# Two units of four experts moved ahead of the last pairs and the loop, and the last W2 in quarter pieces

**Profile.** One profiled execution on the slowest core, in us unless ns is written; L12 is line 12 of the kernel. 1 busy time (PEld: TensorE's weight loads), 2 busy tenths in 40 slices (PEclk: granted clock), 3 DMA queues, 4 the chain that ended last, 5 costly groups with the idle time before them and its releaser, 6 DMA issues.

```text
span 1700.2 us, 19988 instructions
## 1 busy us (share of the span) xinstructions
PE 1534.6 (90%) x8226; PEld 899.7 (53%) x8226; DVE 511.6 (30%) x1413; ACT 257.2 (15%) x582; POOL 3.8 (0%) x6
## 2 busy tenths in 40 slices
PE   5999999989999999767579999999899999998566
PEld 3756788754445454333247567887645454443132
DVE  2378236333121211101033782363321211211101
ACT  2034222021000000000021342220210000000000
POOL 0000000000000000000000000000000000000000
PEclk8999999999999999988799999999999999998787
DMA  9853722948999997999998537229479999999995
GB/s 371 278 192 143 266 108 92 374 177 355 425 418 424 417 425 298 427 429 427 428 404 279 199 129 281 96 103 366 184 316 424 416 426 419 425 426 425 428 427 241
DMA packets 81864, 547.80 MB, mean 322 GB/s; under 512 B 12720, under 2 KB 15536, under 8 KB 50416
## 3 DMA queue, kind: packets, MB, share of 16 engines
q1 hardware_dynamic: 72656, 542.02, 78.6%
q10 hardware_dynamic: 9120, 4.53, 1.0%
HBM read 544.13 MB, written 2.40 MB: 321 GB/s over the span
## 4 chain that ended last, share of the span: by engine, by line
PE 80%; DMA 16%; DVE 2%; SPq 1%; ACT 1%; issue 1%; ACTq 0%; DVEq 0%
PE ps L843 20%; PE ps L665 18%; DMA arena<-exp_w_dram 12%; PE ps L867 10%; PE ps L626 7%; PE ps L813 5%; PE ps L879 4%; PE ps L632 3%; DMA ring<-exp_w_dram 2%; PE ps L535 2%; DMA ring<-ada_w_dram 1%; PE ps L821 1%; PE ps L602 1%; PE ps L597 1%; PE ps L563 1%; PE ps L852 1%
## 5 line engine op out<-in xcount | busy, mean ns | idle before, releaser
L843 PE MATMUL ps<-ring,arena 128*64 128x512 f32 (+1 forms) x1696 | 317.6, 619 | 48.3 <-DMA arena<-exp_w_dram 24.6
L867 PE MATMUL ps<-ring,arena 128*64 128x512 f32 (+1 forms) x864 | 176.6, 640 | 56.9 <-DMA arena<-exp_w_dram 32.9
L843 PEld LDWEIGHTS ps<-ring,arena 128*64 128x64 f32 (+1 forms) x1696 | 96.1, 127 | 249.1 <-issue 249.1
L665 PE MATMUL ps<-hT,ring 128*128 128x256 f32 x768 | 171.4, 379 | 0.0
L665 PEld LDWEIGHTS ps<-hT,ring 128*128 128x128 f32 x768 | 144.1, 190 | 19.4 <-issue 1.0
L665 PE MATMUL ps<-arena,ring 128*128 128x256 f32 x640 | 146.6, 380 | 2.9 <-ACT arena L1160 1.6
L867 PEld LDWEIGHTS ps<-ring,arena 128*64 128x64 f32 (+1 forms) x864 | 53.7, 132 | 175.6 <-issue 175.6
L843 PE MATMUL ps<-arena 128*64 128x512 f32 (+1 forms) x544 | 130.7, 637 | 12.1 <-DMA ring<-exp_w_dram 12.1
L665 PEld LDWEIGHTS ps<-arena,ring 128*128 128x128 f32 x640 | 118.8, 190 | 19.0 <-issue 2.7
L626 PE MATMUL ps<-ring,hT 128*128 128x512 f32 (+1 forms) x320 | 122.1, 544 | 1.9 <-DVE hT L1314 1.9
L813 PE MATMUL ps<-arena 128*128 128x128 f32 x864 | 103.4, 279 | 2.7 <-DVE arena L1676 2.7
(11 more groups left out here) (281 smaller groups left out, 1341.6 us busy)
## 6 DMA issues: line engine op xcount, KB each, us to landing
ring<-exp_w_dram SPq DMA_DIRECT2D x147, 2048.0 KB, 15.4
arena<-exp_w_dram SPq DMA_DIRECT2D x49, 2048.0 KB, 16.4
ring<-ada_w_dram SPq DMA_DIRECT2D x24, 2048.0 KB, 9.5
ring<-w_in_dram SPq DMA_DIRECT2D x12, 2048.0 KB, 16.2
ring<-w_merge_dram SPq DMA_DIRECT2D x12, 2048.0 KB, 9.2
ring<-w_out_dram SPq DMA_DIRECT2D x4, 2048.0 KB, 11.3
ring<-w_o_lru_dram SPq DMA_DIRECT2D x2, 2048.0 KB, 8.4
ring<-w_o_mla_dram SPq DMA_DIRECT2D x2, 2048.0 KB, 19.7
```

Of the source, the lines that this page charges most:

```text
L665: last = mm(out, slot[:, k, cols], src[:, k, :], start=k == 0, stop=k == nk - 1)
L843: last = mm(ps[c, h, :], xTg[:, 4 * part + k, c], weights[i][:, k, h * 512:(h + 1) * 512], start=False, stop=True, skip_group_check=True)
L867: last = mm(ps[c, 2 + h, :], actT[:, f, c], weights[i][:, f, h * 512:(h + 1) * 512], start=f == 0, stop=f == 3)
```

**Starting point.**

- time, median of 3: 1701.8 us (1699.95 to 1704.08)
- the profiled execution: 1702.03 us, span 1700.2 us, mean granted clock 0.954
- TensorE matmul busy: 1534.6 us (90%)
- VectorE busy, ScalarE busy: 511.6 us (30%), 257.2 us (15%)
- transfers: 547.80 MB, mean 322 GB/s
- expert weights: loads of 2 MB: 147 + 49
- the chain that ended last: PE 80%, DMA 16%, DVE 2%

**Computes.**

```python
def _moe(h, p):
    ...
    logits = (t @ p['router_w'] + p['router_b']).astype(jnp.float32)
    top_v, top_i = lax.top_k(logits, TOP_K)
    w_top = jax.nn.softmax(top_v, axis=-1)
    ...
    def expert(acc, e):
        w1, b1, w2, b2, ce = e
        gu = t @ w1 + b1
        gate = jnp.minimum(gu[:, :D_EXPERT], SWIGLU_LIMIT)
        up = jnp.clip(gu[:, D_EXPERT:], -SWIGLU_LIMIT, SWIGLU_LIMIT)
        act = (up + 1.0) * (gate * jax.nn.sigmoid(SWIGLU_ALPHA * gate))
        return acc + ce[:, None] * (act @ w2 + b2), None
```

**Modification.** The units at ranks 19 to 22 and 23 to 26 go in front of the pairs at 15 and 17. The looped unit is still the pair at 17, now number 11 instead of 9, and one unit of four is left behind the loop. Capacities by rank are as before. The four W2 parts of the last unit are loaded as sixteen pieces of 512 KB, first the first quarter (f = 0) of all four experts, then the second, and so on; the semaphore of the f-th buffer counts the four pieces of quarter f. The products go quarter by quarter over both halves of the columns, accumulating in the same banks.

```diff
 UNITS = (pair_at(0), pair_at(2), ((4, 96), (31, 32)), pair_at(5), pair_at(7), pair_at(9), pair_at(11), pair_at(13),
-         pair_at(15), pair_at(17), quad_at(19), quad_at(23), quad_at(27))
+         quad_at(19), quad_at(23), pair_at(15), pair_at(17), quad_at(27))
...
-LOOPED = 9
+LOOPED = 11
...
+LAST = range(len(PARTS) - 4, len(PARTS))
...
+            def load_last_pieces(experts):
+
+                for f in range(4):
+                    b = LAST[f] % BUFS
+                    signal = arr[b] if b < RING else more_arr[b - RING]
+                    for n, e in zip(LAST, experts):
+                        if f == 0:
+                            part_freed(n - BUFS)
+                        dst = ring[:, n % BUFS, :] if n % BUFS < RING else more[n % BUFS - RING]
+                        src = part_source(W2, e).rearrange("o (p k) n -> p (o k) n", p=P)
+                        sp_.dma_start(dst[:, f * D:(f + 1) * D], src[:, f, :]).then_inc(signal, 16)
...
-            for u in range(LOOPED + 1, NU + 1):
-                if u < NU:
-                    ids[u] = [expert_id(slice(t, t + 1)) for t, _ in UNITS[u]]
+            for u in range(LOOPED + 1, NU):
+                ids[u] = [expert_id(slice(t, t + 1)) for t, _ in UNITS[u]]
                 for n, (v, kind, i) in enumerate(PARTS):
                     if (v == u and kind < W2) or (v == u - 1 and kind == W2):
                         load_static(n, ids[v][i])
+            load_last_pieces(ids[NU - 1])
...
+            def last_products():
+
+                weights = [(ring[:, n % BUFS, :] if n % BUFS < RING else more[n % BUFS - RING]).rearrange(
+                    "p (k n) -> p k n", k=4) for n in LAST]
+                for f in range(4):
+                    b = LAST[f] % BUFS
+                    if b < RING:
+                        pe.wait_ge(*now(l, arr[b], 16 * (later_uses(b) + 1 + loads_before(LAST[f]) + 4)))
+                    else:
+                        pe.wait_ge(*now(l, more_arr[b - RING], 16 * (loads_before(LAST[f]) + 4)))
+                    for h in range(2):
+                        for i, c in tiles(NU - 1):
+                            last = mm(ps[c, 2 + h, :], actT[:, f, c], weights[i][:, f, h * 512:(h + 1) * 512],
+                                      start=f == 0, stop=f == 3)
+                        if f == 3:
+                            last.then_inc(g2_mm[h][l], 1)
...
-            w2_products(tiles(NU - 1), part_weights(NU - 1, W2))
+            last_products()
             scatter(units)
```

More of the change, by code:

```diff
@@ L103 @@
 assert len(PARTS) % BUFS == 0 and all(len(slots) == 2 for slots in LOOP_SLOTS)
+LAST = range(len(PARTS) - 4, len(PARTS))
+assert all(PARTS[n][:2] == (NU - 1, W2) for n in LAST)
 XT = N_EXP
@@ L114, in loads_before, with piece_counts @@
     return sum(m not in IN_LOOP for m in range(n % BUFS, n, BUFS))
+def piece_counts(s):
+    return 3 * sum(n % BUFS == s for n in LAST)
 def later_uses(s):
@@ L268, in build @@
         one_col = cst[:, C_ONE:C_ONE + 1]
-        arr = [sem(f"slot{s}_arrived", 16 * (later_uses(s) + 1 + loads_before(len(PARTS) + s))) for s in range(RING)]
-        more_arr = [sem(f"more{i}_arrived", 16 * loads_before(len(PARTS) + RING + i)) for i in range(2)]
+        arr = [sem(f"slot{s}_arrived", 16 * (later_uses(s) + 1 + loads_before(len(PARTS) + s) + piece_counts(s)))
+               for s in range(RING)]
+        more_arr = [sem(f"more{i}_arrived", 16 * (loads_before(len(PARTS) + RING + i) + piece_counts(RING + i)))
+                    for i in range(2)]
         ld_lruw = sem("lruw_in", 32)
```

**After the run.** The edit saved 0.63% of the run time.

The kernel with the change takes 1690.7 us (median of 5, 1688.0 to 1693.4) against 1701.8 us: ratio 0.9937, 95% interval 0.9925 to 0.995. That is 11.1 us gained where 23 were forecast, and 0.7 us above the range's upper end. The profiled execution took 1693.36 us, the longest of the five, so a difference of one or two microseconds between its rows and those of before is scatter.

The account below looks back on a forecast made before the run. Pairs were taken as bound by TensorE, units of four by transfers. Gains of 10.5 + 1.3 + 13 - 2, about 23 us, gave 1679 us, 8 in 10 between 1670 and 1690; faster by over 0.2% had 0.93.

Parts of the forecast that it names:

- 6.5 us gained at each layer's end: End of each layer: only a quarter of the last W2 product follows the last landing, 6.5 us gained, 13 together.
- less 1 us hidden in layer 0: End of layer 0: layer 1's first weights follow the last pieces and may hide 1 us of the gain.
- 2 to 3 us of idle queue in the loop: Layer 0's loop, extra unit: waits inside the loop should still leave 2 to 3 us of bubble.
- 10.5 for the extra unit: Layer 0's extra unit: 13.0 us of lost queue time, less the bubble left, about 10.5 us gained.
- The long dip of the extra unit: Layer 0 before the change: queue at 297 GB/s for 30 us, then 401 for 60, 13.0 us lost.
- The slow way out: Expert stage: clock 0.85 stays with five pair units, 26 us more, extra unit's gain lost, 1716 us; slower had chance 0.04.
- The 0.3 us for each pair behind the units of four: Both layers: the two pairs behind the units of four gain 0.3 us each and layer, 1.3 together.
- The 1 us taken off for smaller transfers: Layer ends: 1 us taken off the gain in case the smaller pieces cost bandwidth.

**Why the prediction got the direction right and the size wrong.**

The kernel went from 1701.8 to 1690.7 us; 1679 was forecast. The direction held, but the gain was half of the 23 us, mainly because the two halves of the change get in each other's way: the pieces (the last unit's W2 in sixteen loads of 512 KB) can only be queued when the last unit's W1 products have freed their buffers, and the new order leaves two W2 loads, not four, to cover that wait, while quarter by quarter only two pieces can follow them early. With the new order and whole W2 parts the kernel gained 7.8 us, with the pieces in the old order 7.1; together they gained 11.1 and not 14.9. With the eight pieces of the first two experts queued ahead of the others, and nothing else altered, the kernel took 1684.6 us: 6.1 us of the 11.7 that were missing.

- **Missing from the sum: the wait of the pieces.** No term stood for it. The buffers of the last unit's W2 are those of its own W1. In the old order four loads of the unit before, 8.4 MB or 19.6 us at 428 GB/s, lay in the queue during those products; in the new one there are two, and quarter by quarter only two pieces of 512 KB could follow them early, 5.2 MB or 12 us together. The queue fell to 334 GB/s in layer 0 and 304 in layer 1 for 10 us each. In layer 1 the last landing came 430.5 us behind the second unit's first W1 product, against 426.5 with whole parts in the same order. The products behind it also ran longer than they need, 3.33 us against 1.92, as they began at a granted clock of 0.50 behind 2.48 us of idle time. With the pieces of two experts queued first the traces have the last landing 1.8 us sooner in layer 1 (428.8) and 2.0 in layer 0 (30.3 us behind the start of the second half of the last unit's W1 products, against 32.3), and what follows it 1.4 and 1.6 us shorter: 6.8 us in the traces for the 6.1 in the medians.
- **6.5 us gained at each layer's end, less 1 us hidden in layer 0: right for the products of layer 1, wrong in layer 0.** This was the forecast of what the pieces bring. At the end of layer 1 the products behind the last landing fell from 9.70 to 3.33 us. In layer 0 the next layer's first weights, 8 MB, are queued behind the last pieces and need 19.6 us at 428 GB/s. Before the change that put their landing at about 879.5 us (an estimate from the last W2's at 859.88), and TensorE came to the last two of them at 880.18: little was left to win there. From the last landing to the modulation's transposes it took 26.13 us before and 24.72 after: 1.4 us, not 5.5. With those loads halved, and the pieces in the old order, that stretch took 18.55 us against 23.15 with them whole: the work of the engines had the gain, and the transfers hid 4.6 us of it.
- **2 to 3 us of idle queue in the loop: it was 5.1.** The extra unit's two W1 loads are issued one by one, each behind W1 products of the pair before it, and nothing else is queued; the rate was 381, 339 and 344 GB/s for 10 us each. With the new order and whole W2 parts, layer 0's last landing came 8.3 us sooner behind the second unit's first W1 product (451.0 us, against 459.3 before), where the forecast has 11.2 (10.5 for the extra unit and 0.65 for the pairs). Two more loads issued ahead of the loop cut the 5.1 us to 1.3. From the loop's first W1 product to the second half of the last unit's W1, which waits for its weights, three traces without these loads have 73.9 us and the two with them 70.5 and 70.6, so the dip cost 3.4 us at that wait. The total shows it less firmly: with the pieces of two experts queued first, these loads took the kernel from 1684.6 to 1681.2 us; without that, they moved the median by 0.7 us only, which the scatter of the runs does not tell from nothing.
- **The rest held, nearly.** The long dip of the extra unit, 13.0 us in layer 0, went. The slow way out, low clock staying with the pairs behind the units of four, did not come: a pair unit there takes 29.74 us from W1 start to W1 start (750.69 to 780.43), against 29.73 before. The 0.3 us for each pair behind the units of four, 0.65 a layer, stands: in layer 1 the last landing came 1.1 us sooner with the order alone (426.5 us behind the second unit's first W1 product, against 427.6). The 1 us taken off for smaller transfers was about half of what they cost: with the pieces alone the queue moved 407 to 413 GB/s over them against 427, 0.9 us in each layer. The Trainium skill's page "DMA: Bandwidth & Descriptors" (section Bandwidth) asks for 1 MiB or more to a transfer for 75% of peak or more; these traces show pieces of 512 KB at 96% of the whole parts' rate, and the measurement decides here.

The excess terms, 6.1 us for the pieces' wait, 5.1 - 2.5 = 2.6 for the loop and 5.5 - 1.4 = 4.1 for the end of layer 0, come to 12.8 us against the 11.7 missing. The 1.6 us by which the pieces' wait lengthened what follows layer 0's last landing stands in the first and in the last of them, and each carries a scatter of 1 to 2 us.

**What to carry to other kernels.**

Where a load waits for products to free its buffer, ask how many bytes stand in the queue during those products: a reordering changes that cover, and a finer order of transfers can take it away though it moves not a byte more. A tail that is shortened ahead of a next stage is worth only what the next stage's own first transfer lets through, so follow that transfer's landing before counting the tail twice. And test the two halves of a change alone: here 7.8 us for the order and 7.1 for the pieces, with 11.1 together, point at the place where they meet.

**What the runs showed of the hardware.**

TensorE's clock cost 1.4 us here that no term counted. At the end of layer 1 in the kernel with the change, behind 2.15 us of idle time, a quarter of the W2 products still began at 0.62 us a product, and slowed to 1.07 within the quarter; behind 2.48 us more the next ran at 1.07 us, with a granted clock of 0.50 (1.2 GHz) in its first 2.56 us, and the quarter took 3.33 us. With the pieces of two experts queued first, and 0.60 us of idle time ahead, the same quarter took 1.92 us at 1.00:

```profile
1674.76 0.62 PE L932 MATMUL ps<-ring,arena 128*32 128x512 f32 x2 [2.15 <-DMA arena<-exp_w_dram]
...
1679.83 1.07 PE L932 MATMUL ps<-ring,arena 128*32 128x512 f32 x2 [2.48 <-DMA arena<-exp_w_dram]
```

```profile
1679.83:1682.39 2.56, 2.56 (x13) 0.59 (x16) 0.00 (x0) 0.56 (x1) 0.00 (x0) 0.50 0.00 0
```

The runs of one kernel lie 3 to 8 us apart (1688.0 to 1693.4 for the change, 1689.2 to 1697.6 with its order alone). Between 380 and 400 us, on work that is the same in all, the granted clock differs from trace to trace: 0.91 in the change's and 1.00 in that of the pieces in halves. That alone does not order the traces: the second unit's first W1 product came at 402.8 us in the first and 400.4 in the second, but at 399.4 in the trace with two loads ahead of the loop, where the clock was 0.91 as well. The cause of the scatter stays open.
